# A mixture of experts with half-size blocks for the two lightest experts, and its expert sets regrouped

## The diff under test

The experts of positions 6 and 7 get 32 slots instead of 64. Their matmuls have 32 stationary columns, four of them side by side on four column groups: gate and up with 256 moving columns each (128 in the last stage), down with 512. The sets go from (0,7,6), (1,5,4), (2,3) to (0,5,4), (1,7,6), (2,3), so their block counts go from (2,1,1), (3,1,1), (2,1) to (2,1,1), (3,half,half), (2,1). Gathers are placed by pieces (a G, U or D of a stage) ahead of the expert that needs them; light blocks have hidden buffers of their own; the ring order (G, U, D of a stage) is unchanged; tokens above 32 in positions 6 and 7 go to spill rounds, of which there may be six instead of five.

```diff
 
 BT = 64
 CAP = (2, 3, 2, 1, 1, 1, 1, 1)
-SETS = ((0, 7, 6), (1, 5, 4), (2, 3))
+HALF = (6, 7)
+SETS = ((0, 5, 4), (1, 7, 6), (2, 3))
 BLOCK_LIST = [(pos, k) for some in SETS for pos in some for k in range(CAP[pos])]
 BLOCKS = len(BLOCK_LIST)
-SPILL = 5
+SPILL = 6
...
-        "cap_number": np.broadcast_to(np.array(CAP)[None, :, None], (P, EXPERTS, EXPERTS)),
+        "cap_number": np.broadcast_to(np.array([BT // 2 if pos in HALF else BT * n for pos, n in enumerate(CAP)])[None, :, None], (P, EXPERTS, EXPERTS)),
...
+def is_half(b):
+    return BLOCK_LIST[b][0] in HALF
+
+
+def columns(b, p):
+    return CH * len(chunks_of(p)) // (4 if is_half(b) else 2)
+
...
+PIECES = [(what, at) for at in range(len(MOE_STEPS)) for what in "GUD"]
+PIECE_AT = {(what, *MOE_STEPS[at][1:]): n for n, (what, at) in enumerate(PIECES)}
+XG_PLACE = {b: (b, 0) if b < 8 else {8: (7, 1), 9: (0, 0), 10: (1, 0), 11: (3, 0)}[b] for b in range(BLOCKS)}
+PICK_PLACE = {b: b if b < 8 else {8: 2, 9: 0, 10: 1, 11: 3}[b] for b in range(BLOCKS)}
+
+
+def gathers():
+
+    places = {}
+    places[blocks_of(5)[0]] = (0, 1, 2)
+    for todo in ((4,), (7, 1), (6,), (2, 3)):
+        first = min(PIECE_AT["G", pos, 0] for pos in todo)
+        todo = [b for pos in todo for b in blocks_of(pos)]
+        first -= 2 * len(todo) + 2
+        for k, b in enumerate(todo):
+            places[b] = (first + 2 * k, first + 2 * k, first + 2 * k + 1)
+    return places
+
+
 def expert_order():
 
-    n = len(MOE_STEPS)
-    after_first, mid, end = ([[] for _ in range(n + 2)] for _ in range(3))
-    early = blocks_of(SETS[0][0])
+    n = len(PIECES)
+    picked, fetched, turned = ([[] for _ in range(n)] for _ in range(3))
+    early = blocks_of(0)
+    for b, (x, y, z) in gathers().items():
+        picked[x] += [("pick", b)]
+        fetched[y] += [("gather", b)]
+        turned[z] += [("turn", b)]
     steps = [("pick", early[0]), ("gather", early[0]), ("turn", early[0])]
-    for b in early[1:]:
-        after_first[0] += [("pick", b), ("gather", b), ("turn", b)]
-    for b in blocks_of(SETS[0][1]):
-        after_first[0] += [("pick", b)]
-        mid[0] += [("gather", b)]
-        end[0] += [("turn", b)]
-    for i, some in enumerate(SETS):
-        first = MOE_STEPS.index((some, some[0], 0))
-        places = [(first + 6, b) for pos in some[2:] for b in blocks_of(pos)]
-        if i:
-            before = MOE_STEPS.index((SETS[i - 1], SETS[i - 1][0], 0))
-            places += [(before + 2 + k, b) for k, b in enumerate(blocks_of(some[0]) + blocks_of(some[1]))]
-        for at, b in places:
-            after_first[at] += [("pick", b)]
-            mid[at] += [("gather", b)]
-            end[at] += [("turn", b)]
-    for at, (_, pos, p) in enumerate(MOE_STEPS):
-        mine = blocks_of(pos)
+    for i, (what, at) in enumerate(PIECES):
+        mine = blocks_of(MOE_STEPS[at][1])
         for x, b in enumerate(mine):
-            steps.append(("G", at, b))
+            if what == "D" and x == max(0, len(mine) - 2):
+                steps.append(("T", at, mine[-1]))
+            steps.append((what, at, b))
+            if what == "U" and x:
+                steps.append(("T", at, mine[x - 1]))
+            if i == 0 and x == 0:
+                for y in early[1:]:
+                    steps += [("pick", y), ("gather", y), ("turn", y)]
             if x == 0:
-                steps += after_first[at]
-        for x, b in enumerate(mine):
-            steps.append(("U", at, b))
-            if x:
-                steps.append(("T", at, mine[x - 1]))
-        steps += mid[at]
-        for x, b in enumerate(mine):
-            if x == max(0, len(mine) - 2):
-                steps.append(("T", at, mine[-1]))
-            steps.append(("D", at, b))
-        steps += end[at]
+                steps += picked[i]
+        steps += fetched[i] + turned[i]
     return scattered(steps)
 
 
 MOE_ORDER = expert_order()
...
-WHICH = {b: k for b, (_, k) in enumerate(BLOCK_LIST)}
+WHICH = {b: 3 if pos in HALF else 2 if pos in some[1:] else k for some in SETS for pos in some for k, b in enumerate(blocks_of(pos))}
...
-LOADS = [(at, what, c) for at, (_, _, p) in enumerate(MOE_STEPS) for what in "gud" for c in chunks_of(p)]
+LOADS = [(at, what.lower(), c) for what, at in PIECES for c in chunks_of(MOE_STEPS[at][2])]
...
-        hid = [xT[:, a * CH:(a + 1) * CH] for a in range(3)]
+
+        def xg_half(b):
+            at = (2 * XG_PLACE[b][0] + XG_PLACE[b][1]) * (XG // 2)
+            return kv_or_h[:, at:at + XG // 2].rearrange("p (j q s) -> p j q s", j=2, q=4)
+
+        hidT_half = kv_or_h[:, 11 * XG + T * P:11 * XG + T * P + XG // 2].rearrange("p (j q s) -> p j q s", j=2, q=4)
+        hid = [xT[:, a * CH:(a + 1) * CH] for a in range(3)] + [xT[:, 4 * CH:4 * CH + CH // 2]]
         xstage = xT[:, 3 * CH:4 * CH]
...
+            def gather_half(b):
+
+                for t in range(T):
+                    for q in range(4):
+                        last = pe.matmul(b[32 * q:32 * q + 32, 0:CH // 2], pick[0:ROWS[t], t, 0:32],
+                                         x_tok[0:ROWS[t], t, q * CH // 2:(q + 1) * CH // 2], start=t == 0, stop=t == T - 1)
+                return last
+
...
+            def gate_or_up_half(b, x, w):
+
+                width = CH * len(w) // 4
+                for k in range(KD):
+                    for q in range(4):
+                        at = q * width
+                        moving = w[at // CH][:, k, at % CH:at % CH + width]
+                        last = pe.matmul(b[32 * q:32 * q + 32, 0:width], x[:, k % 2, k // 2, :], moving,
+                                         start=k == 0, stop=k == KD - 1)
+                return last
+
+            def down_half(b, hT_of, w, first, final):
+
+                per = len(w)
+                for j in range(per):
+                    for m in range(2):
+                        for h in range(2):
+                            for part in range(2):
+                                q = 2 * m + part
+                                f = q * per + j
+                                at = 32 * (2 * h + part)
+                                last = pe.matmul(b[at:at + 32, :], hT_of[:, j, q, :],
+                                                 w[f // FPC][:, f % FPC, h * CH:(h + 1) * CH],
+                                                 start=first and j == m == 0, stop=final and j == per - 1 and m == 1)
                 return last
 
...
-                    gate_or_up(bank(4 + q % 2), xg[b % 8], w).then_inc(e_gu, 1)
+                    if is_half(b):
+                        gate_or_up_half(bank(4 + q % 2), xg_half(b), w).then_inc(e_gu, 1)
+                    else:
+                        gate_or_up(bank(4 + q % 2), xg[XG_PLACE[b][0]], w).then_inc(e_gu, 1)
...
-                    down_rows(bank(Y_BANK[b]), hidT[WHICH[b]], w, p == 0, p == STAGES - 1).then_inc(e_down, 1)
+                    if is_half(b):
+                        down_half(bank(Y_BANK[b]), hidT_half, w, p == 0, p == STAGES - 1).then_inc(e_down, 1)
+                    else:
+                        down_rows(bank(Y_BANK[b]), hidT[WHICH[b]], w, p == 0, p == STAGES - 1).then_inc(e_down, 1)
...
+                n = P // copies
                 for t in range(T):
-                    last = v.tensor_scalar(pick[0:ROWS[t], t, :], slot_number[0:ROWS[t], :], rank(t), None, ALU.is_equal)
+                    last = v.tensor_scalar(pick[0:ROWS[t], t, :].rearrange("p (c s) -> p c s", c=copies),
+                                           slot_number[0:ROWS[t], 0:n].unsqueeze(1).to_broadcast([ROWS[t], copies, n]),
+                                           rank(t), None, ALU.is_equal)
                     if t < T - 1:
...
-            st.did(v.tensor_scalar(extra_blocks, tokens, 0.0, None, ALU.is_gt))
-            for p in range(1, -(-TOK // BT)):
-                st.did(v.scalar_tensor_tensor(extra_blocks, tokens, float(BT * p), extra_blocks, ALU.is_gt, ALU.add))
-            st.did(v.tensor_tensor(extra_blocks, extra_blocks, cap, ALU.subtract))
-            st.did(v.tensor_scalar(extra_blocks, extra_blocks, 0.0, None, ALU.max))
+            st.did(v.tensor_tensor(first, tokens, cap, ALU.subtract))
+            st.did(v.tensor_scalar(extra_blocks, first, 0.0, None, ALU.is_gt))
```

More of the change, by code:

```diff
@@ L337, in expert_order @@
     return scattered(steps)
 MOE_ORDER = expert_order()
+for _b in range(BLOCKS):
+    assert MOE_ORDER.index(("turn", _b)) < min(n for n, y in enumerate(MOE_ORDER) if y[0] == "G" and y[2] == _b)
+    for _place, _last, _next in ((XG_PLACE, "U", "turn"), (PICK_PLACE, "scatter", "gather")):
+        for _x in range(_b):
+            if _place[_x] == _place[_b]:
+                assert max(n for n, y in enumerate(MOE_ORDER) if y[0] == _last and y[1 if _last == "scatter" else 2] == _x)\
+                    < MOE_ORDER.index((_next, _b))
@@ L790, in planned @@
                                      min_val=0, max_val=EXPERTS - 1)
```

(59 more changed lines are left out.)

## What the kernel has to compute

```python
def moe_swiglu(x, w_router, we_gate, we_up, we_down):
    logits = jnp.einsum('btd,de->bte', x, w_router).astype(jnp.float32)
    top_val, top_idx = lax.top_k(logits, TOP_K)
    top_w = jax.nn.softmax(top_val, axis=-1)
    gates = jnp.sum(top_w[..., None] * jax.nn.one_hot(top_idx, N_EXPERTS, dtype=jnp.float32), axis=-2)
    out = jnp.zeros_like(x)
    for e in range(N_EXPERTS):
        out = out + gates[..., e:e + 1] * swiglu(x, we_gate[e], we_up[e], we_down[e])
    return out
```

## Where the time went without the edit

| what | value |
|---|---|
| median of 3 runs | 2060.13 us |
| span of the profiled execution | 2055.2 us |
| TensorE busy | 1891.3 us (92%) |
| VectorE busy | 675.5 us (33%) |
| ScalarE busy | 299.8 us (15%) |
| read from HBM, over the span | 603.33 MB, 329 GB/s with the writes |
| expert weight loads | 168 of 2048.0 KB |
| chain that ended last | TensorE 82%, VectorE 7%, DMA 5% |

### Its profile

How to read it: one execution, slowest core, us unless ns; L and a number is a source line. 1 busy time by engine, 2 the same in 40 slices (tenths; PEclk the granted TensorE clock), 3 DMA queues, 4 the chain that set the end, 5 groups by cost and what they waited for, 6 DMA issues and landing times.

```text
span 2055.2 us, 23726 instructions
## 1 busy us (share of the span) xinstructions
PE 1891.3 (92%) x9458; PEld 884.3 (43%) x9458; DVE 675.5 (33%) x1057; ACT 299.8 (15%) x661; POOL 45.0 (2%) x88
## 2 busy tenths in 40 slices
PE   8998789999999998788899999999999999999993
PEld 4555335877435565234233333433333334333341
DVE  0155643434030255635322122341212223412225
ACT  0055231000000065130101000000001000000000
POOL 0020000000000010000000000000000000000000
PEclk9999889999999999787899999999999999999996
DMA  8497958999997497956489989996959599979970
GB/s 290 141 305 255 297 196 307 349 366 368 374 338 219 152 289 249 298 182 263 155 331 392 372 304 381 395 370 236 395 211 395 195 350 394 387 291 382 393 298 24
DMA packets 240562, 610.83 MB, mean 297 GB/s; under 512 B 13506, under 2 KB 16578, under 8 KB 237378
## 3 DMA queue, kind: packets, MB, share of 16 engines
q1 hardware_dynamic: 236482, 537.70, 72.7%
q0 software_dynamic: 3968, 71.57, 9.3%
HBM read 603.33 MB, written 72.74 MB: 329 GB/s over the span
## 4 chain that ended last, share of the span: by engine, by line
PE 82%; DVE 7%; DMA 5%; ACT 3%; issue 2%; SPq 1%; DVEq 0%; ACTq 0%
PE psum L1212 26%; PE psum L1223 13%; PE psum L1113 8%; PE psum L913 6%; PE psum L867 5%; PE psum L1144 4%; PE psum L915 3%; PE psum L1081 3%; PE psum L980 2%; DMA ring<-in_we_gate 2%; PE psum L1190 2%; PE psum L1230 2%; DMA ring<-in_we_down 2%; PE psum L1203 1%; PE psum L1036 1%
## 5 line engine op out<-in xcount | busy, mean ns | idle before, releaser
L1212 PE MATMUL psum<-ring,kv_or_h 128*64 128x512 f32 (+1 forms) x3072 | 591.7, 542 | 9.2 <-DMA ring<-in_we_gate 4.0
L1212 PEld LDWEIGHTS psum<-ring,kv_or_h 128*64 128x64 f32 x3072 | 225.5, 137 | 364.8 <-issue 336.4
L1223 PE MATMUL psum<-ring,kv_or_h 128*64 128x512 f32 x1344 | 299.8, 600 | 15.1 <-ACT kv_or_h L1480 12.1
L1847 DVE TENSOR_SCALAR q_or_o<-q_or_o 128x512 f32<-128x512 f32 (+1 forms) x48 | 18.9, 394 | 569.7 <-ACT q_or_o L1473 569.7
L1223 PEld LDWEIGHTS psum<-ring,kv_or_h 128*64 128x64 f32 x1344 | 94.9, 138 | 195.6 <-issue 174.8
L1113 PE MATMUL psum<-xT,ring 128*128 128x288 f32 (+2 forms) x768 | 174.2, 391 | 0.7 <-ACT xT L1321 0.7
L1113 PEld LDWEIGHTS psum<-xT,ring 128*128 128x128 f32 x768 | 140.0, 195 | 34.5 <-ACT xT L1321 1.0
L867 PE MATMUL psum<-ident,ring 128*128 128x128 f32 (+1 forms) x952 | 133.5, 288 | 19.9 <-ACT ring L1307 16.5
L1848 DVE RECIPROCAL q_or_o<-q_or_o 128x512 f32<-128x512 f32 (+1 forms) x48 | 141.7, 2953 | 1.7
L867 PEld LDWEIGHTS psum<-ident,ring 128*128 128x128 f32 (+1 forms) x952 | 106.9, 146 | 69.9 <-issue 37.6
L1307 ACT COPY ring<-psum 128x512 f32<-128x512 f32 (+1 forms) x240 | 122.4, 579 | 74.1 <-PE psum L867 73.8
(11 more groups left out here) (222 smaller groups left out, 1228.9 us busy)
## 6 DMA issues: line engine op xcount, KB each, us to landing
ring<-in_we_gate SPq DMA_DIRECT2D x56, 2048.0 KB, 15.5
ring<-in_we_up SPq DMA_DIRECT2D x56, 2048.0 KB, 16.7
ring<-in_we_down SPq DMA_DIRECT2D x56, 2048.0 KB, 18.0
ring<-in_cache_sb_k SPq DMA_DIRECT2D x128, 256.0 KB, 4.4
ring<-in_cache_sb_v SPq DMA_DIRECT2D x128, 256.0 KB, 4.2
out<-in_cache_swa_k POOLq DMA_DIRECT2D x16, 2040.0 KB, 11.5
out<-in_cache_swa_v POOLq DMA_DIRECT2D x16, 2040.0 KB, 12.5
ring<-in_w_in SPq DMA_DIRECT2D x12, 2048.0 KB, 20.4
```

The costliest lines, as they stand in the source:

```text
L1212: last = pe.matmul(b[BT * h:BT * h + BT, 0:width], x[:, k % FPC, k // FPC, :], moving, start=k == 0, stop=k == KD - 1)
L1223: last = pe.matmul(b[BT * h:BT * h + BT, :], hT_of[:, j, half, :], f[:, h * CH:(h + 1) * CH], start=first and half == 0 and j == 0, stop=f ...
```

## Timing with the edit

The kernel now needs 1.9% more time.

| kernel | median, us | ratio to the kernel before (95% interval) |
|---|---|---|
| before (4 runs) | 2060.18 | |
| changed (4 runs) | 2096.5 | 1.0186 (1.0166 to 1.0206) |

A forecast was written before the change was run, and what follows sets the result against it. Weight loads were taken to bound the gaps between the three-block expert's products, so little of the removed TensorE work would count. From 2060, 25 us saved (22 in gaps, 3 outside) and 6 given back made about 2041 us, range 2010 to 2063.

The forecast's parts named there:

- The first set keeps its shape, so nothing is won there: First set, block counts (2,1,1) unchanged: no saving there; the same was said of the last set, (2,1).
- a few us of it saved: Smaller gathers and transposes: some 4 us of work vanish, with 3 us of saving counted outside the four gaps.
- Half blocks take about half as long: Expert products of the two half blocks: 0.13 against 0.22 us per matmul, so 71 us of TensorE work vanish.
- The gaps are held by the loads: Between the three-block expert's down and next gate products: nine loads of 5.35 us with two whole stages between.
- its floor of 52 us: First gap: 48 us of loads plus about 4 of latency, already 52.3 us before, so halving products saves nothing.
- 4 us of latency: Gap with two whole stages: about 4 us added to the 48 us of nine loads.
- 31 to 36 were estimated: Gap with a short stage in it: floor of 31 to 36 us, against about 40 of work before.
- 22 us saved in the gaps: Four gaps of the three-block expert: 22 us saved in all by halving the light products there.
- 0 + 4 + 8 + 10: Savings in us put on the four gaps, in order; those also holding gathers and scatters were called above their floor.
- 5 to 7 us given back by the clock after the gaps: Start of the three-block product: TensorE, half idle in the gaps, gets a lower clock, costing 5 to 7 us.
- The slower side was put down to a spill round: A lightest expert over 32 tokens is loaded anew: at least 112 us, about 2175 us; chance of slower 0.16.
- roughly 75 us of TensorE work: Two half blocks: 71 us of product work vanish, and some 4 us of gathers and transposes.

## Afterwards

### Why the prediction was wrong

The main cause of the slower kernel is the new places of the picks, gathers and turns, not the half blocks: with the half blocks kept and these three put back where they had been, the kernel took 2049.1 us, against 2096.5 us with the change; the kernel before took 2060.2 us beside the change and 2058.6 us beside that run. Most of the cost is TensorE standing still for VectorE and running slowly after it: with each pick one piece (one gate, up or down product of a stage) ahead of its gather the time fell to 2080.8 us, and with scatters moved behind the gathers of their piece as well to 2056.3 us, all gathers still late in the set ahead of their experts.

- **"The first set keeps its shape, so nothing is won there", and nothing lost: this step failed.** Set 1, of the experts of positions 0, 5 and 4, has the same products in both kernels and took 28 us longer (set 2 began at 1376.9 instead of 1348.8 us). The diff's rewritten order of gathers was priced as work, a few us of it saved, and not as an order between two engines. The pick went into the same piece as its gather. In a one-block expert, VectorE then had 4.5 us of work on the gate product (three instructions, the longest a reciprocal of 3.35 us) and 1.4 us of adds ahead of a pick of 0.66 us, and TensorE idled 6.17 us. A gather or turn right behind a scatter waited up to 5.03 us for the add that frees its PSUM bank. Waits for picks rose from 0.2 to 14.8 us, those of turns for adds from 6.9 to 22.5 us: 30.2 us of idle TensorE in all.
- VectorE runs its instructions in their order, as the pick shows, which follows that work and the adds without a break. The Trainium skill, "PSUM — Partial Sum Buffer", section "Engine vs sequencer instructions", says that VectorE's queue is strictly first in, first out; the trace agrees, with a pick done at 1321.1 us though it depended on nothing later than the gather before it.
- **Half blocks take about half as long: right.** Gate and up of a half block took 7.11 us at full clock where a full one takes 13.9, the down product 3.64 against 7.09.
- **The gaps are held by the loads: right, but for the last gap of the changed kernel.** A gap is the time from the end of a down product of the three-block expert to its next gate product (the last: to set 3); set 2 has four. The first, which was said to stay at its floor of 52 us, took 52.0 us, 21.1 us of it waits for loads (7.14 + 6.35 + 3.00 + 4.57); nine loads of 5.35 us make 48 of it, and what was called 4 us of latency is the rest, which no run shows by itself. The gap with a short stage in it, the second, took 36.2 us, where 31 to 36 were estimated. With half blocks at the old places, half the bytes for the two half experts and the same matmuls, the four gaps shrank from 171.1 to 115.3 us and the kernel from 2049.1 to 1987.7 us.
- **22 us saved in the gaps: too much.** With the old places it was 13.2 us (0.3 + 4.5 + 1.5 + 6.9, where 0 + 4 + 8 + 10 were put). The third gap was taken to hold gathers and scatters above its floor. It held none and took 48.0 us before, 47.3 us with the change and 46.5 us at the old places: it was already near its floor. In the changed kernel the last gap, which got two of the moved gathers, grew from 43.4 to 52.6 us, with waits of 3.98 and 2.14 us for their picks, and the sum of the gaps rose by 3.8 us.
- **5 to 7 us given back by the clock after the gaps: right in size for what it covered.** At the old places the three-block expert's first products took 36.93 instead of 34.55 us and 16.20 instead of 13.90, and set 3's first 9.20 instead of 7.09, 6.8 us in all. Not seen was that the same happens after the waits for VectorE, where twelve gather matmuls took 5.58 instead of 2.94 us at a granted clock of 0.50; in the product ahead of the wait it was 1.00. It was 0.89 over the last 96.5 us of set 1 and 1.00 in the same products of the kernel before. The Trainium skill, "TensorE: Matmul & The Clock Gate", section "HAM oscillation — how this bites in real kernels", describes tiles that begin at half clock because each follows a wait for a load; the trace agrees, with a clock of 0.78 in the first gap (1445 to 1497 us), where TensorE was busy for 29.39 of 52 us, and 0.97 in the same gap of the kernel before (1415 to 1467 us).
- **The slower side was put down to a spill round.** None ran, and the loss came by a way that was not named.

Half blocks and grouping alone are worth 9.5 us, 2058.6 to 2049.1, of the roughly 75 us of TensorE work that they were expected to remove. 7 us lie between the reordered late gathers (2056.3 us) and the old places. More short waits for ScalarE's copies (4.6 us at the scatters) and VectorE's products (10.7 against 7.3 us) stand in the trace there, and three gathers more in the last stretch of set 1, but no run separates these. Other groupings of the half blocks were not tried.

### What to carry to other kernels

A small operation of another engine (here a pick of 0.66 us) should be issued a whole product ahead of the matmul that needs it: its price is the queue in front of it, and then the clock. Before halving TensorE work, count the loads that must arrive in each gap of the heavy expert; where the gap already takes their number times the time of one, less TensorE work does not shorten it. Fewer bytes did here; more slots were not tried. When a diff moves helper steps beside its main idea, put them back first: that one run told the two apart here.

### What was not expected of the hardware

Short pauses cost more than their length. After 6.17 us of waiting the next 12 gather matmuls took 2.64 us more than usual and the next product 1.54 us more: over two thirds of the wait again. Later in the same kernel, gathers behind waits of 2.49 and 2.14 us took 4.59 and 4.52 us. Waits of up to 1.0 us, as they stand between many products of the kernel before, left its clock at 1.00 in 17 of the 19 stretches of 50 us from 1040 to 1990 us and at 0.97 in the other two. Four column groups of 32 kept their rate with 256 moving columns: 128 instructions in 7.11 us, 0.056 us each, half of the 0.114 us that a 512-column one takes at the same width (32 in 3.64 us).
